# First layer of a three-part network: q from unshifted tokens, the shift added from a product with the kept q weights, and another order of the first loads

## The chip, the cores and the metric

The kernel runs on one core of one Trainium2 chip. The metric is the device time of one execution in microseconds (us). Before the change it is 1302.0 us, the median of 3 runs from 1301.07 to 1302.79. All tensors are float32; many products are made from a high part (fp32r) and a low part, the rest of the value. Engines are named as in the profile: PE multiplies, DVE is the vector engine, ACT the scalar engine, POOL is GpSimd, SP the engine whose queue issues most loads.

## What is computed

The whole is two network blocks over 256 tokens (four rows of 64) of width 1,024, with a context of 256 tokens. Only the first layer's head matters here:

```python
sh1_l, sc1_l, g1_l, sh2_l, sc2_l, g2_l = jnp.split(jax.nn.silu(c) @ ada_w[i] + ada_b[i], 6, axis=-1)
hl = modulate(rms_norm(xl, norm_mix[i]), sh1_l, sc1_l)
...
sh1_c, sc1_c, g1_c, sh2_c, sc2_c, g2_c = jnp.split((jax.nn.silu(c_ctx) @ ada_w[i] + ada_b[i])[None], 6, axis=-1)
hc = modulate(rms_norm(xc, norm_mix[i]), sh1_c, sc1_c)
...
yl, yc = even_mixer(hl, hc, ev_w_in[j], dn_conv[j], ...)
```

modulate multiplies the normalized tokens by one plus a scale and adds a shift; both are vectors of 1,024, one pair for the tokens and one for the context. The mixer multiplies the result by ev_w_in: its first 512 columns give q, for the tokens alone, the next 512 k and the next v, for tokens and context, then z and a pooling branch. q, k and v pass a convolution over three neighbours and a SiLU. A delta-rule mixer, expert layers and a second block follow.

## The kernel before, in words

Everything is written out by hand per engine: five programs (PE, SP, POOL, ACT, DVE) that meet at semaphores. Each engine runs its own list in order.

**Weights.** SP loads chunks of 1,024x512 (2 MB) in the order of the list `stream` (L441 to L473) into a ring of four slots; a chunk is issued when the slot's former one is released (`free_slot`, L1382). The stream begins with four modulation chunks of ada_w: chunks 0 and 1 give the shift, 2 and 3 the scale. Then q, k, a modulation chunk, v, two modulation chunks, z, the pooling weights, and the rest of the 24 modulation chunks. ACT's queue loads vectors, x (1 MB) and the context (1 MB) at L1597 to L1599; SP waits for both ahead of chunk 2 (L1434).

**Modulation.** `ada_mm` (L602) multiplies silu(c) and silu(c_ctx) by one chunk: eight matmuls of 128x512 into four partition groups. ACT copies the bank (`ada_copy`, L1677), `ada_turn` (L617) transposes the copy in four pieces, and DVE adds up the parts and the bias (`ada_bias`, L2188) into MOD. `ada_step` (L661) turns the last chunk, for which it waits for ACT's copy, and multiplies the next.

**Tokens.** ACT squares and sums x and the context (L1665) and makes a first root; DVE refines it (L2247 to L2250) and scales four tiles XN of 128 tokens (L2252); PE transposes them (L638 to L643), and DVE and ACT copy the banks to hT. DVE then multiplies x's half by the gain and adds the shift (L2268), ACT does the same for the context (L1701 to L1706). ACT writes the high part XHI1, DVE the low part XLO1 (`first_low`, L2272).

**Products.** A 512-column chunk has four quarters of 128 columns. The first two q quarters are multiplied in full precision from hT (L679). For every later quarter ACT writes a high part of the weights (`high`, L1580), DVE the low part (`split`, L2146), in two buffers in turn, and PE makes three products per 128 rows (L689 to L691):

```python
                        pe.matmul(b[:, 0:width], hi[:, k, :], XHI1[:, k, 0:width], start=k == 0, stop=False)
                        pe.matmul(b[:, 0:width], hi[:, k, :], XLO1[:, k, 0:width], start=False, stop=False)
                        mm = pe.matmul(b[:, 0:width], lo[:, k, :], XHI1[:, k, 0:width], start=False, stop=k == KD - 1)
```

k waits per row block for `first_split`, DVE's count of low parts. ACT copies each q, k or v bank into a convolution buffer CB (L1729), and DVE runs three operations per tile (L2297 to L2299), with one `split` ahead of each tile from the fourth on. PE runs (L721 to L729): four warm-up matmuls, q, transposes of meta and vectors (`late_vectors`, L651), a modulation step, k, a step, v, a step, z. Products for the gates read hT (L742). The mixer after that is a list of small steps (`mixer_steps`, L69) which all engines walk; it holds further modulation steps, of the kinds "ada" and "ada_product".

POOL makes constants and masks at the start and then waits for the mixer (L1515), where it multiplies by masks (L1533) and scales keys and values (L1537).

## Time and profile before

| | us |
|---|---|
| median of 3 runs | 1302.0 |
| lowest, highest | 1301.07, 1302.79 |
| the profiled execution, its time | 1303.09 |
| its span, first to last instruction | 1301.2 |
| its mean granted clock of PE | 0.943 |

Busy in the span: PE 1127.3 us, DVE 629.3, ACT 453.3, POOL 78.4. Times within the span count from its start. The granted clock is a share of 2.4 GHz: 1.00, or 0.50, which is 1.2 GHz. In a stretch's row, "DMA share" is the mean busy share of the core's 16 DMA engines. An idle time in brackets stands before an instruction, with what ended it.

### The profile page before, as it was taken

How to read it: one execution, taken by the hardware profiler on the slowest of the kernel's cores; microseconds unless marked ns; L12 is line 12 of the kernel's file. 1: busy time of each engine (PE TensorE's matmuls, PEld its weight loads, DVE VectorE, ACT ScalarE, POOL GpSimd, SP SyncE). 2: the span in 40 equal slices, each digit the busy share in tenths (PEclk: the TensorE clock that was granted, in tenths of full speed). 3: DMA queues.
4: the chain of work that ended last, by engine and by line, in shares of the span. 5: the costliest groups of instructions: out<-in, count | busy, mean ns of one | idle time of the engine just before them, and what ended most of it. 6: DMA issues, size and time to landing. Idle time of an engine off the chain costs nothing.

```text
span 1301.2 us, 19504 instructions
## 1 busy us (share of the span) xinstructions
PE 1127.3 (87%) x8166; PEld 841.6 (65%) x8166; DVE 629.3 (48%) x1168; ACT 453.3 (35%) x835; POOL 78.4 (6%) x118
## 2 busy tenths in 40 slices
PE   5899999999996756799999675669999999999898
PEld 3677758896842312269984231326999779999856
DVE  4655876656520201156753010114885489655584
ACT  3535534322410000044341000002664666533473
POOL 3000224540000000000000000000100000000000
PEclk8999999999997888799999888879999999999999
DMA  9937765119989999995878999999345305454100
GB/s 326 330 129 262 285 230 199 66 43 391 421 353 422 420 421 421 415 325 194 324 305 343 422 419 422 422 417 353 130 150 175 130 1 184 141 194 165 46 2 32
DMA packets 104187, 339.17 MB, mean 261 GB/s; under 512 B 7849, under 2 KB 10774, under 8 KB 81574
## 3 DMA queue, kind: packets, MB, share of 16 engines
q1 hardware_dynamic: 97408, 334.51, 66.3%
q10 hardware_dynamic: 6694, 3.43, 1.0%
q8 instruction: 65, 1.06, 0.3%
q14 instruction: 20, 0.16, 0.0%
HBM read 336.88 MB, written 1.05 MB: 260 GB/s over the span
## 4 chain that ended last, share of the span: by engine, by line
PE 60%; DMA 13%; SPq 11%; DVE 10%; ACT 4%; issue 2%; ACTq 0%; DVEq 0%
PE bank L712 8%; PE bank L714 8%; PE bank L713 8%; SPq L1409 7%; DMA weight_ring<-in_w_up_dram 5%; PE bank L1065 4%; SPq L1420 4%; PE bank L612 3%; DVE arena L2137 3%; DMA arena<-in_w_up_dram 3%; DMA arena<-in_w_gate_dram 3%; PE bank L689 2%; PE bank L570 2%; PE bank L690 2%; DVE weights_low L2137 2%
## 5 line engine op out<-in xcount | busy, mean ns | idle before, releaser
L2137 DVE TENSOR_TENSOR weights_low<-weight_ring,weights_high 128x1024 fp32r<-128x1024 f32 x150 | 183.5, 1225 | 146.5 <-ACT weights_high L1591 146.1
L1591 ACT ACTIVATE weights_high<-weight_ring 128x1024 fp32r<-128x1024 f32 x150 | 158.2, 1056 | 187.9 <-PE bank L714 173.6
L712 PE MATMUL bank<-input_high,weights_high 128*128 128x272 f32 (+1 forms) x672 | 195.3, 291 | 4.7 <-DVE input_low L2137 2.3
L714 PE MATMUL bank<-input_high,weights_low 128*128 128x272 f32 (+1 forms) x672 | 192.0, 286 | 0.0
L713 PE MATMUL bank<-input_low,weights_high 128*128 128x272 f32 (+1 forms) x672 | 191.5, 285 | 0.0
L2137 DVE TENSOR_TENSOR arena<-arena,bank 128x512 f32<-128x512 f32 (+1 forms) x38 | 24.6, 651 | 224.4 <-PE bank L1065 211.0
L712 PEld LDWEIGHTS bank<-input_high,weights_high 128*128 128x128 f32 x672 | 126.7, 189 | 9.1 <-issue 4.9
L714 PEld LDWEIGHTS bank<-input_high,weights_low 128*128 128x128 f32 x672 | 126.9, 189 | 0.0
L713 PEld LDWEIGHTS bank<-input_low,weights_high 128*128 128x128 f32 x672 | 126.7, 189 | 0.1
L712 PE MATMUL bank<-raw_high,weights_high 128*128 128x272 f32 (+1 forms) x320 | 92.5, 289 | 2.0 <-DVE weights_low L2137 2.0
L714 PE MATMUL bank<-raw_high,weights_low 128*128 128x272 f32 (+1 forms) x320 | 91.2, 285 | 0.0
L1065 PE MATMUL bank<-weight_ring,arena 128*32 128x512 f32 x448 | 64.0, 716 | 30.2 <-DMA weight_ring<-in_w_up_dram 17.2
L1065 PE MATMUL bank<-arena 128*32 128x512 f32 x384 | 55.8, 725 | 26.5 <-DMA arena<-in_w_up_dram 17.9
L713 PE MATMUL bank<-raw_low,weights_high 128*128 128x256 f32 (+1 forms) x256 | 72.9, 285 | 0.0
L2137 DVE TENSOR_TENSOR arena<-arena 128x272 f32<-128x272 f32 (+12 forms) x99 | 55.8, 570 | 22.7 <-ACT arena L1977 10.7
L712 PEld LDWEIGHTS bank<-raw_high,weights_high 128*128 128x128 f32 x320 | 60.1, 188 | 3.8 <-DVE weights_low L2137 3.2
L1065 PEld LDWEIGHTS bank<-weight_ring,arena 128*32 128x32 f32 x448 | 16.3, 129 | 71.1 <-issue 66.9
L714 PEld LDWEIGHTS bank<-raw_high,weights_low 128*128 128x128 f32 x320 | 60.3, 188 | 0.0
L2140 DVE SCALAR_TENSOR_TENSOR arena<-arena,vectors 128x272 f32<-128x272 f32 (+2 forms) x106 | 56.9, 539 | 2.9
L1065 PE MATMUL bank<-expert_slots,arena 128*32 128x512 f32 x192 | 34.2, 876 | 27.9 <-DMA expert_slots<-in_w_up_dram 18.0
L612 PE MATMUL bank<-weight_ring,silu_c 128*32 128x512 f32 x384 | 49.1, 631 | 10.5 <-DMA weight_ring<-in_ada_w_dram 10.5
L2140 DVE SCALAR_TENSOR_TENSOR residual<-bank,modulation,residual 128x256 f32<-128x256 f32 x80 | 36.1, 484 | 41.7 <-PE bank L991 25.3
(467 smaller groups left out, 1969.6 us busy)
## 6 DMA issues: line engine op xcount, KB each, us to landing
weight_ring<-in_ada_w_dram SPq DMA_DIRECT2D x24, 2048.0 KB, 10.2
weight_ring<-in_w_gate_dram SPq DMA_DIRECT2D x16, 2048.0 KB, 24.6
arena<-in_w_down_dram SPq DMA_DIRECT2D x16, 2048.0 KB, 32.7
arena<-in_w_gate_dram SPq DMA_DIRECT2D x12, 2048.0 KB, 21.4
arena<-in_w_up_dram SPq DMA_DIRECT2D x12, 2048.0 KB, 33.0
weight_ring<-in_w_up_dram SPq DMA_DIRECT2D x12, 2048.0 KB, 27.7
weight_ring<-in_even_w_in_dram SPq DMA_DIRECT2D x9, 2048.0 KB, 9.2
expert_slots<-in_w_up_dram SPq DMA_DIRECT2D x8, 2048.0 KB, 32.6
```

The source lines that it names most:

```text
L570: mm = pe.transpose(dst, src, ident[0:k, 0:k])
L612: mm = pe.matmul(b[j:j + 32, :], CS[:, 2 * k:2 * k + 32], w[:, k, :], start=k < 4, stop=k >= 4)
L689: pe.matmul(b[:, 0:width], hi[:, k, :], XHI1[:, k, 0:width], start=k == 0, stop=False)
L712: pe.matmul(b[:, 0:width], hi[:, k, :], high[:, k, t0:t0 + width], start=k == 0, stop=False)
L713: pe.matmul(b[:, 0:width], hi[:, k, :], low[:, k, t0:t0 + width], start=False, stop=False)
L714: mm = pe.matmul(b[:, 0:width], lo[:, k, :], high[:, k, t0:t0 + width], start=False, stop=k == KD - 1)
L1065: mm = pe.matmul(b[32 * e:32 * e + 32, :], XG[:, 2 * q + k, 32 * e:32 * e + 32], w[e][:, k if by_quarter else 2 * (q % 2) + k, :], start=q ...
L1409: sp.dma_start(dst, src).then_inc(landed[slot_of(cn)], 16)
L1420: sp.dma_start(dst.rearrange("p (e n) -> p e n", e=2), src).then_inc(landed[slot_of(cn)], 16)
L1591: act.activation(WHI[:, j % 2], quarter_of(j), ACT.Copy).then_inc(weights_high, 1)
L2137: return dve.tensor_tensor(out_, a, b, op)
L2140: return dve.scalar_tensor_tensor(out_, a, s, b, op0, op1)
```

## The change

The modulation chunks come in the order 2, 3, 0, 1, so the scale first; the stream becomes scale, scale, q, shift, shift, k, and then as before. x is loaded in two pieces by ACT's queue, the context in two by SP's, behind q and ahead of the first shift chunk. SP no longer waits for x and context.

x alone is normalized, transposed and multiplied by its gain. All four q quarters are multiplied in full precision from these unshifted tokens. Between them PE does the context's transposes and the two shift chunks. Then `shift_product` multiplies the shift by the q weights, which are still in their ring slot (it is released only there); ACT copies the bank to QBP, `shift_turn` transposes it, DVE sums to QB and adds it to the four q tiles in CB, ahead of the first convolution. The context gets its gain in one DVE operation. XHI1 (ACT, with the shift as a bias) and XLO1 (DVE) are made for both halves after the shift is known, with the first k quarter's weight parts ahead of row block 4. POOL adds the shift to hT itself in four operations of 128x1024 as soon as all low parts are written; only the gates' product waits for it. The modulation chunk that preceded k is multiplied behind k's first quarter. Three small loads of ACT's queue are issued later, behind XHI1.

Elsewhere, steps of the kind "ada_product" multiply first and turn the chunk before behind that, and the warm-up of three matmuls ahead of the output product moves ahead of the last turn.

```diff
-        ada_src = [cols(ada_w[i // 12], 512 * (i % 12)) for i in range(24)]
-        stream = ada_src[0:4]
+        ada_order = [2, 3, 0, 1] + list(range(4, 24))
+        ada_src = [cols(ada_w[i // 12], 512 * (i % 12)) for i in ada_order]
+        stream = []
         ev = ev_w_in[0]
         QKV = 3 * 512
-        ada_at = [0, 1, 2, 3]
+        ada_at = []
         W_EV = []
-        for src in ((ev, 0), (ev, 512), None, (ev, 1024), None, None, (ev, QKV), (ev, QKV + 512 + 16), None, None, None):
+        for src in (None, None, (ev, 0), None, None, (ev, 512), None, (ev, 1024), None, None, (ev, QKV), (ev, QKV + 512 + 16),
+                    None, None, None):
...
-            ada_mm()
-            for tt in range(2 * TT):
+            def token_turns(tt):
+
                 pe.wait_ge(tokens_ready, tt + 1)
                 for kh in range(2):
                     b = s_open() if tt % 2 else v_open()
-                    mm = transposes(b, [(b[:, k * P:k * P + P], XN[:, tt, (4 * kh + k) * P:(4 * kh + k + 1) * P]) for k in range(4)])
+                    mm = transposes(b, [(b[:, k * P:k * P + P], XN[tt][:, (4 * kh + k) * P:(4 * kh + k + 1) * P]) for k in range(4)])
                     (s_close if tt % 2 else v_close)(mm, ("tokens", tt))
-            for i in range(3):
+
+            def ada_turn_now():
+
+                pe.wait_ge(scalar_drained, ada["copied"])
+                ada_turn()
+
+            for tt in range(TT):
+                token_turns(tt)
+            for i in range(2):
+                warm(3)
                 ada_mm()
-                pe.wait_ge(scalar_drained, ada["copied"] - 1)
-                ada_turn()
-            pe.wait_ge(scalar_drained, ada["copied"])
-            ada_turn()
+                ada_turn_now()
...
-            def ada_step():
-
-                if ada["turned"] < ada["next"]:
-                    pe.wait_ge(scalar_drained, ada["copied"])
+            def ada_step(turn_behind=False):
+
+                copied, turned = ada["copied"], ada["turned"] < ada["next"]
+                if turn_behind:
+                    ada_mm()
+                if turned:
+                    pe.wait_ge(scalar_drained, copied)
                     ada_turn()
-                ada_mm()
+                if not turn_behind:
+                    ada_mm()
...
+            def unshifted_product(between):
+
+                cn = W_EV[0]
+                arrive(cn)
+                for m in range(4):
+                    b = s_open()
+                    for k in range(KD):
+                        if m == 0:
+                            pe.wait_ge(h_scaled, k + 1)
+                        mm = pe.matmul(b[:, 0:T], chunk(cn)[:, k, m * P:m * P + P], hT[:, k, 0:T], start=k == 0, stop=k == KD - 1)
+                    s_close(mm, ("qkv", m))
+                    between(m)
+
+            def shift_product():
+
+                cn = W_EV[0]
+                pe.wait_ge(shift_ready, 2)
+                shifts = MOD[:, 0, :, :].rearrange("p c r -> p (c r)")
+                b = s_open()
+                for k in range(KD):
+                    j = 32 * (k % 4)
+                    mm = pe.matmul(b[j:j + 32, :], shifts[:, 2 * k:2 * k + 32], chunk(cn)[:, k, :], start=k < 4, stop=k >= 4)
+                released[cn] = (scalar_filled, s_close(mm, "shift_parts"))
+
+            def shift_turn():
+
+                pe.wait_ge(scalar_drained, mark["shift_parts"])
+                b = v_open()
+                v_close(transposes(b, [(b[:, f * P:f * P + P], QBP[:, f * P:f * P + P]) for f in range(4)]), "shift_parts_turned")
...
+            def after_q(m):
+
+                if m == 1:
+                    for tt in (2, 3):
+                        token_turns(tt)
+                if m == 2:
+                    ada_mm()
+                if m == 3:
+                    ada_turn_now()
+                    ada_mm()
+                    ada_turn_now()
+
+            def after_k(m):
+
+                if m == 0:
+                    shift_turn()
+                    ada_step()
+
             warm(4)
-            first_product(0, 0, T, s_open, s_close, "qkv")
+            unshifted_product(after_q)
             late_vectors()
-            ada_step()
-            first_product(1, 4, 2 * T, s_open, s_close, "qkv")
+            shift_product()
+            first_product(1, 4, 2 * T, s_open, s_close, "qkv", between=after_k)
...
             pe.wait_ge(small_in, 16 * n_small)
+            pe.wait_ge(h_shifted, 4)
...
+                    ada_step(turn_behind=kind == "ada_product")
...
+            warm(3)
             pe.wait_ge(scalar_drained, ada["copied"])
...
-                if cn == 2:
-                    sp.wait_ge(x_in, 16)
-                    sp.wait_ge(ctx_in, 16)
+                if cn == 3:
+                    for i in range(TT):
+                        sp.dma_start(XIN[TT + i], ctx[0][i * P:i * P + P, :]).then_inc(ctx_in, 16)
...
+            then(pool.memset(MOD[:, 0, :, :], 0.0))
...
+            pool.wait_ge(first_split, 2 * KD)
+            for r in range(2):
+                for k in (0, 4):
+                    h = hT[:, k:k + 4, r * T:r * T + T]
+                    pool.tensor_tensor(h, h, last(MOD[:, 0, k:k + 4, r], T), ALU.add).then_inc(h_shifted, 1)
...
+            hidden_tokens(1)
+            for _ in range(2):
+                ada_copy()
+            act.wait_ge(edges_ready, 1)
+            conv_input(0, 1)
+            act.wait_ge(ctx_in, 16 * TT)
+            token_squares_of(1, context_squares)
+            conv_input(1, 1)
+            hidden_tokens(3)
+            conv_input(2, 1)
             ada_copy()
-            for tt in (1, 3):
-                for kh in range(2):
-                    b = take()
-                    drained(act.activation(hT[:, 4 * kh:4 * kh + 4, tt * P:tt * P + P], bank(b, 4, P), ACT.Copy))
-            for _ in range(3):
-                ada_copy()
-
+            conv_input(3, 1)
+            ada_copy()
+            b = take()
+            drained(act.activation(XH[:, :, 0:META], bank(b, KD, META), ACT.Copy))
+
+            act.wait_ge(shift_ready, 2)
+            act.wait_ge(context_scaled, 1)
+            scaled_tiles[0] += KD
             for k in range(KD):
-                scaled_tiles[0] += 1
-                act.wait_ge(h_scaled, scaled_tiles[0])
-                act.activation(XHI1[:, k, 0:T], hT[:, k, 0:T], ACT.Copy).then_inc(h_ready, 1)
+                if k == 4:
+                    high()
+                for r, done in enumerate((h_ready, context_high)):
+                    s = slice(r * T, r * T + T)
+                    act.activation(XHI1[:, k, s], hT[:, k, s], ACT.Identity, bias=MOD[:, 0, k, r:r + 1]).then_inc(done, 1)
+                if k == 1:
+                    b = take()
+                    drained(act.activation(QBP, b[:, :], ACT.Copy))
             high()
-            high()
-            for half in range(2):
-                ks = range(4 * half, 4 * half + 4)
-                for k in ks:
-                    act.activation(XHI1[:, k, T:2 * T], hT[:, k, T:2 * T], ACT.Identity, scale=gain[:, k, 1:2],
-                                   bias=MOD[:, 0, k, 1:2]).then_inc(context_high, 1)
-                act.wait_ge(context_high, 4 * half + 4)
-                for k in ks:
-                    h = hT[:, k, T:2 * T]
-                    act.activation(h, h, ACT.Identity, scale=gain[:, k, 1:2], bias=MOD[:, 0, k, 1:2]).then_inc(context_scaled, 1)
-            high()
+            for dst, src in small_src[:n_small]:
+                act.dma_start(dst, src, allow_slow_non_contiguous=True).then_inc(small_in, 16)
...
+            for t in range(4, 12):
+                act.wait_ge(conv_out, t - 3)
+                conv_input(t, 2)
+                high()
+                if t in (4, 7, 11):
                     ada_copy()
-                if t >= 3:
-                    silu_qkv(t - 3)
+                if t == 4:
+                    silu_qkv(0)
+                silu_qkv(t - 3)
...
+            def first_low(k, r, signal):
+
+                dve.wait_ge(signal, k + 1)
+                s = slice(r * T, r * T + T)
+                stt(XLO1[:, k, s], hT[:, k, s], MOD[:, 0, k, r:r + 1], XHI1[:, k, s].bitcast(F32), ADD, SUB).then_inc(first_split, 1)
...
+            token_roots(0)
+            for _ in range(2):
                 ada_bias()
-
             for r in range(2):
                 ins = stt(gain[:, :, r], MOD[:, 0, 8:16, r], 1.0, vec("norm_mix", 0, 8), ADD, MUL)
             then(ins)
             dve.wait_ge(vector_drained, n["v"])
-            dve.wait_ge(scalar_drained, mark[("tokens", 3)])
-
+            dve.wait_ge(scalar_drained, mark[("tokens", 1)])
             for k in range(KD):
                 h = hT[:, k, 0:T]
-                dve.tensor_scalar(h, h, gain[:, k, 0:1], MOD[:, 0, k, 0:1], MUL, ADD).then_inc(h_scaled, 1)
+                dve.tensor_scalar(h, h, gain[:, k, 0:1], None, MUL).then_inc(h_scaled, 1)
             dve.memset(CB[:, :, :, 0:1], 0.0)
             dve.memset(CB[:, :, :, T + 1:T + 2], 0.0).then_inc(edges_ready, 1)
 
-            def first_low(k, t0, signal):
-
-                dve.wait_ge(signal, k + 1)
-                tt(XLO1[:, k, t0:t0 + T], hT[:, k, t0:t0 + T], XHI1[:, k, t0:t0 + T].bitcast(F32), SUB).then_inc(first_split, 1)
-
+            token_roots(1)
+            dve.wait_ge(vector_drained, n["v"])
+            dve.wait_ge(scalar_drained, mark[("tokens", 3)])
+            h = hT[:, :, T:2 * T]
+            tt(h, h, last(gain[:, :, 1], T), MUL).then_inc(context_scaled, 1)
+            for half in range(2):
+                ada_bias(shift_ready, half + 1)
             for k in range(KD):
+                if k == 4:
+                    split()
                 first_low(k, 0, h_ready)
-            split()
-            split()
-            for k in range(KD):
-                first_low(k, T, context_scaled)
+                first_low(k, 1, context_high)
             split()
             vec_copies((1, 2))
             tt(gain_sq, vec("norm_final", 0, 8), vec("norm_final", 0, 8), MUL)
+            b = take()
+            parts = b[:, :].rearrange("p (f q s) -> p f s q", f=4, q=4)[:, :, 0, :]
+            drained(dve.reduce_sum(QB, parts, AX.X), True)
+            dve.wait_ge(scalar_drained, mark[("qkv", 3)])
+            v = CB[:, :, 0, 1:1 + T]
+            then(tt(v, v, last(QB, T), ADD))
 
             for t in range(12):
-                if t >= 3:
+                if t >= 4:
```

## Rows read from the trace of the kernel before

**Rows 1.** The page, first part: busy time, share of the span, instructions.

```profile
PE 1127.3 (87%) x8166; PEld 841.6 (65%) x8166; DVE 629.3 (48%) x1168; ACT 453.3 (35%) x835; POOL 78.4 (6%) x118
```

**Rows 2.** Chain of waits, 0 to 200 us: start, us, what.

```profile
12.47 22.66 DMA weight_ring<-in_ada_w_dram
35.18 3.13 PE bank L612 x16
```

**Rows 3.** Stretches: us, busy of each engine (x instructions), PE clock, DMA share, GB/s.

```profile
20.00:22.00 2.00, 2.00 (x11) 2.00 (x10) 1.06 (x2) 0.36 (x1) 0.00 (x0) 0.50 1.10 293
...
36.00:38.00 2.00, 2.00 (x12) 0.21 (x4) 0.00 (x0) 0.00 (x0) 0.00 (x0) 0.50 1.05 387
...
50.00:52.00 2.00, 2.00 (x19) 2.00 (x18) 0.97 (x3) 2.00 (x5) 0.00 (x0) 1.00 1.05 387
...
62.00:64.00 2.00, 2.00 (x10) 1.64 (x9) 1.93 (x4) 0.00 (x0) 0.00 (x0) 1.00 0.13 48
```

**Rows 4.** Timeline, 11 to 72 us: start, us, engine, instructions, idle before.

```profile
11.30 1.06 ACT L1665 ACTIVATE arena<-arena 128x1024 f32<-128x1024 f32 x1 [1.53 <-DMA arena<-in_ctx_dram]
11.31 0.69 DVE L2184 COPY residual<-bank 128x512 f32<-128x512 f32 x1 [0.16 <-PE bank L596]
...
14.09 0.17 DVE L2202 TENSOR_SCALAR arena<-arena 128x4 f32<-128x4 f32 x1 [2.08 <-ACT arena L1669]
...
15.09 2.74 DVE L2252 TENSOR_SCALAR arena<-arena 128x1024 f32<-128x1024 f32 x4
...
24.46 1.92 PE L612 MATMUL bank<-weight_ring,silu_c 128*32 128x512 f32 x16
...
40.07 0.66 PE L570 MATMUL bank<-ident,ada_partials 128*128 128x128 f32 x4 [0.75 <-ACT ada_partials L1681]
...
40.57 2.00 PE L578 MATMUL bank<-upper_then_ones 128*128 128x272 f32 x8
...
42.41 7.07 PE L679 MATMUL bank<-arena,weight_ring 128*128 128x256 f32 x32
...
55.26 0.37 SPq L1380 DMA_DIRECT2D weight_ring<-in_ada_w_dram  x1
...
71.94 1.23 DVE L2137 TENSOR_TENSOR weights_low<-weight_ring,weights_high 128x1024 fp32r<-128x1024 f32 x1 [2.40 <-ACT weights_high L1591]
```

**Rows 5.** The stretch of k's four quarters, columns as in rows 3.

```profile
58.87:81.36 22.49, 22.49 (x100) 18.14 (x97) 14.86 (x24) 7.85 (x12) 0.00 (x0) 1.00 0.47 173
```

**Rows 6.** Groups by form, 0 to 60 us: busy, mean ns, idle before.

```profile
L1591 ACT ACTIVATE weights_high<-weight_ring 128x1024 fp32r<-128x1024 f32 x4 | 4.1, 1045 | 0.0
L2137 DVE TENSOR_TENSOR weights_low<-weight_ring,weights_high 128x1024 fp32r<-128x1024 f32 x3 | 3.6, 1221 | 0.5 <-ACT weights_high L1591 0.5
...
L2140 DVE SCALAR_TENSOR_TENSOR arena<-arena,vectors 128x256 f32<-128x256 f32 x4 | 1.9, 485 | 0.1
...
L2297 DVE TENSOR_SCALAR arena<-arena,vectors 128x256 f32<-128x256 f32 x2 | 0.7, 348 | 0.0
```

**Rows 7.** Instructions of L1628, a copy with a bias: ns min/median/max, start of first and last.

```profile
L1628 ACT ACTIVATE input_high<-arena,modulation x8: 491/492/508, 571.8 to 574.6; 128x256 fp32r<-128x256 f32 x8
```

**Rows 8.** Timeline of DVE and POOL in the mixer, 204 to 244 us.

```profile
204.69 2.27 POOL L1533 TENSOR_TENSOR arena<-arena 128x512 f32<-128x512 f32 x2 [4.24 <-PE bank L854]
...
205.04 0.87 DVE L2137 TENSOR_TENSOR arena<-arena,backward_direction 128x48 f32<-128x48 f32 x1
...
242.88 1.34 DVE L2137 TENSOR_TENSOR arena<-arena,small 128x512 f32<-128x512 f32 x1
```

**Rows 9.** Instructions of L1537, POOL's multiplication by a broadcast vector.

```profile
L1537 POOL TENSOR_TENSOR arena<-arena,small x8: 1047/1050/1502, 229.9 to 286.2; 128x512 f32<-128x512 f32 x8
```

**Rows 10.** Chain of waits, 195 to 345 us.

```profile
196.00 0.60 ACT ada_partials L1681
...
200.18 0.44 PE bank L570 x4
...
320.60 0.60 ACT ada_partials L1681
```

More of the change, by code:

```diff
@@ L293, in build @@
         PICKD = in_arena("direction_head_picks", [P, 8], F32R, 23520)
[L294 to L295 removed]
+        XIN = [at(o, 2, 1024)[:, i, :] for o in (8192, 4096) for i in range(2)]
+        XN = [at(o, 2, 1024)[:, i, :] for o in (16640, 18704) for i in range(2)]
+        QBP = at(20752, 512)
         MIN = at(6144, 1024)
@@ L1754, in _ @@
             logs()
+            act.wait_ge(small_in, 16 * n_small)
+            act.activation(alog, alog, ACT.Exp)
             act.wait_ge(gate_args, 1)
```

109 lines of the change are left out of this document (45 added, 64 removed).

## The prediction

> **What bounds the kernel now.** I read the page first: TensorE (PE) is busy 87% of the span [rows 1]. The chain of waits gives the start: until 35.18 us it is nearly all transfers, at the last 22.66 us of modulation weights, then one modulation product of 3.13 us [rows 2]; from k's start on it is PE almost alone. In the stretches, DMA moves 387 GB/s while q is multiplied and falls to 48 GB/s at 62 us, so loads lead early and no longer after that [rows 3]. PE starts q at 42.41 us [rows 4] and k at 58.87 us [rows 5]. So the change can gain only by ending the k product sooner than now, at 81.36 us, where the 22.49 us of its four quarters end [rows 5]; what follows hangs on PE, VectorE (DVE) and ring slots that PE frees, with no slack in the chain, so I carry a shift at 81 us to the end one for one. All terms are set against the profiled execution, 1303.1 us (span 1301.2, some 1.9 around it); it lies 1.1 above the median of 1302.0, and I subtract that at the end. No change means within 0.2%, 2.6 us.
>
> **Start of q.** Now 10.5 MB (x, context, four modulation chunks) land between about 5 and 35.18 us: 2.87 us per MB. After the change x, two scale chunks and q are needed, 7.3 MB, so q lands at 26. The context (8.4 MB) follows at 29, the shift chunks at 35 and 41, k at 47. PE itself: DVE ends its x copies at 12.0 [rows 4], 1.0 of root work (14.09 to 15.09), 0.7 for a first normalized tile, then eight transposes twice at 0.11 each (1.8; four take 0.44 in the chain [rows 10]), warm-up matmuls (four now take 2.0, so three 1.5), a modulation product 1.92 (24.46), copy and turn 1.15, warm-up, product, copy again, then 2.3 from turn to q (40.07 to 42.41) [rows 4]. That adds up to about 26.5. I take **27**, 15.4 sooner than now. The clock is the risk: after an idle stretch of 4 us the product at 35.18 cost 3.13 instead of 1.92 and the granted clock was 0.50, 1.2 GHz [rows 2 to 4]. If PE is slow through this chain, q starts at 30.
>
> **From q to the shift.** All four q quarters are now multiplied in full precision: 16 products of 128x256 took 7.07 [rows 4], so 14.1. The first two end at 34.1. The context's squares on ScalarE (ACT) can start at 31 (it has landed, and q's first tile is copied first): 2.7 as now (11.30 to the seeds' end at 14.05), then 1.0 roots, 0.7 first tile, so PE waits about 1.4 and transposes 1.8. The two shift chunks are ready by then and cost 2 x 1.92; turns and the wait for a copy 1.6; meta and vectors 1.1. Sum: 27 + 14.1 + 1.4 + 1.8 + 3.8 + 1.6 + 1.1 = 50.8. The new product of the shift with q reads the same sizes as a modulation product, so 1.9: PE is through at **52.5**, and ACT sees the shift at 50.4. Here the early start is nearly spent: before, all of q was through at 55 (its ring slot's next load was issued at 55.26 [rows 4]).
>
> **The handover to k.** Now XHI1 and XLO1 of the context are made while q runs. After the change both halves wait for the shift. ACT makes sixteen 128x256 copies with a bias; one lasts 492 ns [rows 7], about 0.40 apart. The first four take 1.6; the copy of the shift's parts waits for PE (to 52.4) and takes 0.6; four more tiles 1.6; then the high part of the first k weights, 1.045, and DVE's low part, 1.22 [rows 6]. So k starts at **56.8**, against 58.9 now, with PE idle 4.5 before it. A modulation chunk that was multiplied ahead of k (1.92) now comes behind its first quarter with the shift's turn (0.44). It could load only when the shift product frees q's ring slot, at 52.4: now such a load issued at 55.26 has drained by about 62.3 [rows 3, 4], 7 us. So it is there at 60, before the quarter ends at 62.4. The v chunk queued behind it on SP needs 5.5 more, at 66: also in time. The second k quarter starts at 64.8 and ends at 70.4. With nothing else, k would end at 64.8 + 16.8 = 81.6, level with now.
>
> **The queue on DVE.** DVE ends the sixteen low parts at 60.8 (eight after 56.8, at 0.5 each [rows 6]). Ahead of the low part of the third k quarter stand, in its order: a split 1.2, vector copies and gains 0.6, the reduction 0.2, the addition of the shift to q (128x1024 with two SBUF inputs, 1.2 as the split), four convolutions of a 128x256 tile (one 0.35 and two 0.5, 1.31 together), and the split: 60.8 + 9.8 = 70.8. That is 0.4 behind PE, so there is no cover left on DVE. And GpSimd (POOL) starts its four additions to hT exactly at 60.8. Its queue is otherwise empty there and nobody needs them before the gates' product behind z, but they are not free. When POOL's 128x512 addition runs, a DVE operation with two SBUF inputs stands until it is over: 128x48 elements, started at 205.04, took 0.87 us and ended with the first of two POOL operations that fill 204.69 to 206.96; 128x512 took 1.34 at 242.88 [rows 8], where 128x1024 otherwise takes 1.22. POOL's form with a broadcast took 1.05 for 512 columns [rows 9]; for 1,024 I bound it by 1.05 and 2.1 and take 1.95, since the elements dominate. The engines then alternate: POOL 62.0 to 64.0 holds up the gains, its second to 66.0 the addition, its third to 69.2 and its fourth to 71.5 the first convolution. DVE's queue ends at 77.6 instead of 70.8. PE waits from 70.4 to 77.6, **7.2 us**. Bounds: nothing if the additions do not collide, 8 if all do in full.
>
> By the Trainium skill, "SBUF — State Buffer", section "Who interferes with whom", the second to issue fully blocks where DVE has two SBUF inputs and GpSimd reads SBUF; this trace agrees, with the 0.87 us above.
>
> **Clock.** PE then restarts after 7 us of idling. After the two gaps before, it worked at 0.50, still at 20 to 22 us (from 16.05 on) and at 36 to 38 us [rows 3]: 3.4 to 6 us each. I charge half of 5: 2.5. The earlier gap of 4.5 may slow k's first quarter by 1.5, but that is swallowed by the wait, since DVE's queue hardly hangs on it.
> So k ends at 77.6 + 5.6 + 2.5 + 5.6 = 91.3, **9.9 later**.
>
> **The moved turns and warm-up.** With the product ahead of the turn, the wait for the 0.60 copy at 196.00 disappears from the chain: gain 0.65 [rows 10]. At 320.60 the same copy now hides under the warm-up, but the product behind waits for DVE's split of the input anyway: 0.15 [rows 10]. The other turned steps show no wait for a copy: 0. POOL's memset of MOD takes 0.1 at the start, ahead of the constants' semaphore, while the first vectors are still loading: 0, and 0.1 if that cover were gone. The three small loads move from the first tokens to behind XHI1, at about 60 us; the gates' product behind z needs them: 0. The alog exponential (0.2) moves into a stretch where ACT is idle: 0.
>
> Sum: 1303.1 + 9.9 - 0.8 = 1312.2 in the profiled run's terms, **1311** as a median.
>
> **Rivals.**
> 1. No collision. POOL's four additions fall into DVE's gaps, or hold it for less than 1 us in all. Then k ends at 82 to 83.6: 81.6 + 0.4 for DVE, and 0 to 1.6 for a slow first quarter. Against 81.36 and minus 0.8: 1302 to 1303.5, say **1303**. For it: DVE idles 2.40 us before each split in the k stretch now (71.94) [rows 4]. Against: these exist because DVE is far ahead there; after the change it is behind.
> 2. It is faster: the early loads win. The mechanism is the handover: if PE is not kept by the order of its queue, the shift can be known when its last chunk has landed (41) plus product, copy and turn (3), at 44 instead of 50. PE's own list forbids that in full; but if q starts at 25 and the context's wait vanishes, 3.5 us come forward, and DVE's queue with them. Together with no collision: k ends at 78.1, 3.3 sooner, with the 0.8: **1298**. It decides when DVE's queue ends before 68. Against it: q's load alone gives 26.
> 3. Both clocks fall badly: q from 30 (3 us late) and the whole collision: **1314**.
> 4. The change doesn't do what it says: q would still start near 42, if its load waited for something. SP's list has no wait ahead of it but the first vectors and its slot is new, so I give this 2 in 100; it would cost the 15.4 us of the early start: **1326**.
>
> **Chances.** The collision: 0.64, and rival 3, its upper end, is 0.10 of that. No collision or hardly any (rival 1): 0.22, of which 0.16 lies within 0.2% and 0.06 above. Faster (rival 2): 0.12. Rival 4: 0.02. Slower by over 0.2%: 0.72; within: 0.16; faster: 0.12. The collision's own range is 1306 (POOL's additions at their lower bound of 1.05 each: DVE's queue ends at 74.8, k at 86.0 without clock loss) to 1315 (rival 3 with the upper bounds). To leave out no more than 2 in 10, the range reaches down to 1300.5, across the no-collision case.
>
> **What would show it.** q's first 128x256 product at 27, k's first at 57, MATMULs of k's third quarter after an idle stretch of PE of about 7 us that ends with weights_low on DVE; four POOL additions of about 2 us from 61 on, and DVE operations with two SBUF inputs stretched to end with them; granted clock 0.50 for some us from 77. It is wrong if DVE runs at its usual durations beside POOL, if PE's wait stands elsewhere (before k's first quarter, or for a modulation chunk), or if q starts after 30.

## The result and the profile after

The changed kernel takes 1311.7 us (median of 4 runs, 1308.5 to 1314.7) against 1302.0 (4 runs, 1301.07 to 1302.79): ratio 1.0078, 95% interval 1.0063 to 1.0092. It is slower. The profiled execution took 1313.08 us, with a span of 1311.3. Its runs lie further apart than those of before; the last experiments come back to that.

The page's busy times of the engines. Against [rows 1], TensorE (PE) is busy 9.7 us longer in a span that is 10.1 longer; GpSimd (POOL) 10.3 longer.

```profile
PE 1137.0 (87%) x8182; PEld 848.1 (65%) x8182; DVE 634.1 (48%) x1173; ACT 448.1 (34%) x828; POOL 88.7 (7%) x123
```

The start of the chain of waits (start, us, what), to be read against [rows 2]: the wait for the first load now ends at 26.4 us, with q's weights.

```profile
4.92 21.49 DMA weight_ring<-in_ev_w_in_dram
26.45 3.73 PE bank L712 x16
```

The timeline of PE from q to the end of k, against [rows 4, 5]. In these rows L712 is q, L724 the product of the shift, L694 the first of k's three products, L616 a modulation product. The last column is the idle time before the row and what ended it.

```profile
26.45 7.17 PE L712 MATMUL bank<-arena,weight_ring 128*128 128x256 f32 x32
...
50.40 1.92 PE L724 MATMUL bank<-weight_ring,modulation 128*32 128x512 f32 x16
56.83 0.80 PE L694 MATMUL bank<-first_input_high,weights_high 128*128 128x512 f32 x1 [4.51 <-DVE weights_low L2207]
...
65.82 1.92 PE L616 MATMUL bank<-weight_ring,silu_c 128*32 128x512 f32 x16
...
75.68 0.50 PE L694 MATMUL bank<-first_input_high,weights_high 128*128 128x512 f32 x1 [2.15 <-DVE weights_low L2207]
...
89.07 1.92 PE L616 MATMUL bank<-weight_ring,silu_c 128*32 128x512 f32 x16
```

q starts 16 us sooner, the shift product (L724) is through at 52.3, and k starts at 56.83 instead of 58.87 after 4.51 us without work. Its third quarter starts behind a second gap of 2.15 us; the modulation product behind k stands at 89.07. In the kernel before, the product of that place stood here:

```profile
81.89 1.93 PE L612 MATMUL bank<-weight_ring,silu_c 128*32 128x512 f32 x16
```

Both gaps end with VectorE's (DVE's) low part of k weights. DVE's timeline from the first quarter to the third split:

```profile
61.50 1.36 DVE L2207 TENSOR_TENSOR small<-vectors 128x8 f32<-128x8 f32 x1
65.93 0.18 DVE L2373 TENSOR_REDUCE small<-bank 128x4 f32<-128x16 f32 x1 [3.07 <-PE bank L574]
66.14 1.49 DVE L2207 TENSOR_TENSOR arena<-arena,small 128x1024 f32<-128x1024 f32 x1
67.67 1.87 DVE L2388 TENSOR_SCALAR arena<-arena,vectors 128x256 f32<-128x256 f32 x1
...
70.50 0.35 DVE L2388 TENSOR_SCALAR arena<-arena,vectors 128x256 f32<-128x256 f32 x1
...
74.41 1.22 DVE L2207 TENSOR_TENSOR weights_low<-weight_ring,weights_high 128x1024 fp32r<-128x1024 f32 x1
```

POOL's timeline over the same time is its four additions:

```profile
60.03 2.80 POOL L1574 TENSOR_TENSOR arena<-arena,modulation 128x1024 f32<-128x1024 f32 x1 [43.96 <-DVE first_input_low L2210]
62.80 1.89 POOL L1574 TENSOR_TENSOR arena<-arena,modulation 128x1024 f32<-128x1024 f32 x1
64.65 1.89 POOL L1574 TENSOR_TENSOR arena<-arena,modulation 128x1024 f32<-128x1024 f32 x1
66.51 2.88 POOL L1574 TENSOR_TENSOR arena<-arena,modulation 128x1024 f32<-128x1024 f32 x1
```

They fill 60.03 to 69.38, 9.35 us in all. Two take 1.89 us. The first and the last take 0.9 to 1.0 more: each starts while DVE is at an operation with two SBUF inputs (the split from 59.87 to 61.1, the sum of the shift to 67.63). In turn a DVE operation on eight columns takes 1.36 us beside the first addition, and the first convolution operation (L2388) takes 1.87 beside the last, until 69.54; its sisters, once POOL is done, take 0.35. Then the split and PE's restart.

The granted clock in stretches of PE (us, busy, clock, DMA share, GB/s), at k and at the mixer's end:

```profile
56.00:61.00 5.00, 4.17 (x10) 0.51 1.08 383
61.00:66.00 5.00, 5.00 (x24) 0.81 1.00 318
66.00:71.00 5.00, 5.00 (x30) 1.00 0.99 375
71.00:76.00 5.00, 2.85 (x12) 1.00 0.13 50
76.00:81.00 5.00, 5.00 (x16) 0.66 0.20 39
...
318.00:320.00 2.00, 2.00 (x16) 0.73 1.05 397
320.00:322.00 2.00, 2.00 (x11) 0.50 1.03 407
322.00:324.00 2.00, 2.00 (x12) 0.50 1.02 403
324.00:326.00 2.00, 2.00 (x13) 0.56 1.03 412
```

The clock falls to 0.50 (1.2 GHz) behind each of the two gaps, as forecast for the second. It is also there at the mixer's end, where the stretches of before show 1.00:

```profile
318.00:320.00 2.00, 2.00 (x21) 1.00 1.02 397
320.00:322.00 2.00, 1.28 (x14) 1.00 1.02 410
```

The account of this profile against that of before: +7.2 up to the product behind k (89.07 against 81.89); +2.6 from there to the permutation of the mixer's output (335.86 against 326.03, so +9.8 in all); +0.3 behind that. The permutations, in the changed kernel and then in the kernel before:

```profile
335.86 1.45 PE L1001 MATMUL bank<-ident,arena 16*32 16x16 f32 x32
```

```profile
326.03 1.45 PE L946 MATMUL bank<-ident,arena 16*32 16x16 f32 x32
```

The +7.2 is the change at work. The +2.6 is a mixture that experiments have to take apart.

### The profile page after: what moved, and what is told of

The parts are those of the page before. It is cut to its first block, busy times and chain, and to the rows that moved or that the text cites. A ratio compares the mean times of both kernels' runs of the same rounds, so it can differ in the third digit from the quotient of the medians.

```text
span 1311.3 us, 19540 instructions
## 1 busy us (share of the span) xinstructions
PE 1137.0 (87%) x8182; PEld 848.1 (65%) x8182; DVE 634.1 (48%) x1173; ACT 448.1 (34%) x828; POOL 88.7 (7%) x123
## 4 chain that ended last, share of the span: by engine, by line
PE 61%; DMA 12%; DVE 10%; SPq 10%; ACT 4%; issue 2%; ACTq 0%; DVEq 0%
PE bank L747 8%; PE bank L749 8%; PE bank L748 7%; SPq L1463 7%; DMA weight_ring<-in_w_up_dram 5%; PE bank L1119 4%; SPq L1474 3%; DVE arena L2207 3%; PE bank L616 3%; DMA arena<-in_w_up_dram 3%; DMA weight_ring<-in_w_down_dram 2%; PE bank L1170 2%; PE bank L574 2%; DVE weights_low L2207 2%; PE bank L694 2%
## 5 line engine op out<-in xcount | busy, mean ns | idle before, releaser
L1119 PE MATMUL bank<-weight_ring,arena 128*32 128x512 f32 x448 | 64.5, 720 | 31.7 <-DMA weight_ring<-in_w_up_dram 18.8
L1119 PE MATMUL bank<-arena 128*32 128x512 f32 x384 | 54.3, 707 | 26.1 <-DMA arena<-in_w_up_dram 17.7
L2207 DVE TENSOR_TENSOR arena<-arena 128x272 f32<-128x272 f32 (+12 forms) x101 | 58.6, 587 | 24.0 <-ACT arena L2047 10.7
L1119 PEld LDWEIGHTS bank<-arena 128*32 128x32 f32 x384 | 14.2, 126 | 59.5 <-issue 57.7
## 6 DMA issues: line engine op xcount, KB each, us to landing
weight_ring<-in_w_gate_dram SPq DMA_DIRECT2D x16, 2048.0 KB, 24.9
```

The costliest lines, as they stand in the source:

```text
L1119: mm = pe.matmul(b[32 * e:32 * e + 32, :], XG[:, 2 * q + k, 32 * e:32 * e + 32], w[e][:, k if by_quarter else 2 * (q % 2) + k, :], start=q ...
L2207: return dve.tensor_tensor(out_, a, b, op)
```

## The experiments

The theory after the result: k is late for two things that work together, POOL's additions that hold DVE ahead of the third split, and the idle time and lower clock at the handover. Rivals: POOL's additions lie in DVE's own waits and cost nothing; or the lower clock is the whole of it. Two measures serve here. **H** is the distance from k's first product to the modulation product behind k (before 58.87 to 81.89, 23.0; after 56.83 to 89.07, 32.2). **M** is the distance from there to the output's permutation (before 244.1; after 246.8). Both leave the start of the kernel out. A part of H, from k's first product to the first of its third quarter, repeats best: it is 18.85 us in all four profiles of kernels whose code up to there is the changed one's (this one and e5, e8, e9 below), while H as a whole is 32.2, 30.7, 32.1 and 33.2 in them.

**e1: POOL held back.** One wait makes POOL's additions start after the convolutions of q and k; the additions themselves stay.

```
             pool.wait_ge(first_split, 2 * KD)
+            pool.wait_ge(conv_out, 8)
```

> The changed kernel with one more wait for POOL: its four additions to hT start only after the eighth convolution, in the v stretch, where DVE idles. Theory (the additions hold DVE's queue): in the changed kernel the addition of the shift to q took 1.49 us and the first convolution's first operation 1.87 instead of 1.2 and 0.35, so DVE's queue ends 1.8 us sooner; PE's wait before k's third quarter falls from 2.2 to under 0.5 us, and the clock does not fall there (another 1.4): k ends at 85.3 instead of 88.7, and the time falls by 3 to 4 us to about 1308. Rival (DVE's queue is simply too long, POOL costs nothing): the wait stays at 2 us and the time at 1311.

Measured: 1305.65 us (1303.11 to 1312.39, 10 runs), ratio 1.0037, interval 1.0023 to 1.0051. The second gap is gone but for 0.4 us; PE's waits from 50 to 92 us (total, times, longest) are

```profile
PE bank L694 <- DVE weights_low L2208: 4.9, 2, 4.5
```

and DVE's convolution operations have their usual mean again, 0.35 (after: 0.73 over the same four):

```profile
L2389 DVE TENSOR_SCALAR arena<-arena,vectors 128x256 f32<-128x256 f32 x4 | 1.4, 349 | 0.0
```

H is 28.9 (58.05 to 86.93), 3.3 less. Of the 3.3, 1.8 lie ahead of the third quarter (17.07 instead of 18.85) and 1.6 behind it, where the clock stays up. Moved to 92 us, POOL's work (91.99 to 100.43) holds DVE as before: a split takes 2.36 us there instead of 1.23, and a convolution operation of 512 columns 2.12 instead of 0.48.

```profile
91.99 8.44 POOL L1575 TENSOR_TENSOR arena<-arena,modulation 128x1024 f32<-128x1024 f32 x4 [75.71 <-DVE arena L2211]
...
96.32 2.36 DVE L2208 TENSOR_TENSOR weights_low<-weight_ring,weights_high 128x1024 fp32r<-128x1024 f32 x1 [4.81 <-ACT weights_high L1653]
98.60 2.12 DVE L2389 TENSOR_SCALAR arena<-arena,vectors 128x512 f32<-128x512 f32 x1
```

But DVE had been idle for 4.81 us ahead of that split, and PE waits for nothing from 80 to 112 us. So the collision is real, and where DVE has slack it costs no time. By the ratios, holding POOL back takes away 0.25 to 0.41 of the 0.62 to 0.78% of loss (the two series of the changed kernel), about half.

**e2: no idle PE ahead of k.** Nine warm-up products bridge the handover; POOL stays where the change has it.

```
             shift_product()
+            warm(9)
             first_product(1
```

> The changed kernel with nine warm-up matmuls behind the shift product, which fill PE's 4.5 us of idling ahead of k. Theory: k's first quarter runs at full clock, 5.6 instead of 8.6 us, so the turn of the shift's parts comes at 62.9 instead of 65.5; but then POOL's additions (60 to 69.4) stand in front of more of DVE's queue, whose end hardly moves (76 to 77 us), so PE's wait before the third quarter grows to 5 to 6 us and the time stays within 1 us of the changed kernel's 1311. Rival (the losses add up): PE's 3 us are gained in full, about 1308. Second rival (the slow quarter has another cause than the idling): it still takes 8.6 us, and nothing changes.

Measured: 1312.0 us (1309.51 to 1315.55, 6 runs), ratio 1.0087, interval 1.0071 to 1.0103: nothing gained. The first quarter runs at the full clock, so the reduction on DVE comes sooner and meets more of POOL's work. DVE's timeline:

```profile
62.96 1.37 DVE L2208 TENSOR_TENSOR small<-vectors 128x8 f32<-128x8 f32 x1
64.63 0.18 DVE L2374 TENSOR_REDUCE small<-bank 128x4 f32<-128x16 f32 x1 [0.30 <-PE bank L574]
64.84 2.40 DVE L2208 TENSOR_TENSOR arena<-arena,small 128x1024 f32<-128x1024 f32 x1
67.27 1.87 DVE L2389 TENSOR_SCALAR arena<-arena,vectors 128x256 f32<-128x256 f32 x1
69.17 2.52 DVE L2211 SCALAR_TENSOR_TENSOR arena<-arena,vectors 128x256 f32<-128x256 f32 x2
```

and PE, ahead of the third quarter:

```profile
76.80 0.79 PE L694 MATMUL bank<-first_input_high,weights_high 128*128 128x512 f32 x1 [4.57 <-DVE weights_low L2208]
```

The time won in the first quarter is waited away ahead of the third: from k's first product to there it is 18.50 us, 0.35 less than in the changed kernel. H is 31.7 (58.30 to 89.97), within the 30.7 to 33.2 of the changed kernel's profiles. Against the usual durations (0.17, 1.23, 0.35, 1.01) DVE lost 5.4 us here, 4.2 of it behind the reduction; in the changed kernel's profile it was 3.0, and 1.8. That the clock is the whole of it is refuted.

**e3: both edits together** (e1's wait and e2's warm-up).

> Both edits of the two kernels before: POOL's additions later and nine warm-up matmuls ahead of k. Theory (the two losses hide each other, together they give all): first quarter 5.6 us, DVE's queue at usual durations, its end at 70.8, PE's wait 0.4, k ends at 82.0 against 88.7 in the changed kernel: 6.7 us less, 1305. Rival (no interplay): the sum of the two single gains. If k ends at 82 and the time is still over 1306, the rest was lost later, at the end of the mixer.

Measured: 1303.84 us (1302.05 to 1310.69, 11 runs), ratio 1.0019, interval 1.0008 to 1.0031. H is 26.1 (59.47 to 85.54): 3.3 from POOL and 2.8 more from the warm-up. The 2.8 lie ahead of the third quarter (14.26 against e1's 17.07), where the warm-up brought 0.35 while POOL was in the way. The parts do not add; the second counts only once the first is gone. What H still has over before's 23.0 is mainly the modulation product and turn that now stand inside k (1.9 + 0.5), and the wait of 0.4 ahead of the third quarter.

**e4: the kernel before with nothing but the moved turns and the moved warm-up.**

```
             def ada_step(turn_behind=False):
...
+                if turn_behind:
+                    ada_mm()
                 if turned:
                     pe.wait_ge(scalar_drained, copied)
                     ada_turn()
+                if not turn_behind:
+                    ada_mm()
```

> The kernel before with only the moved turns and the moved warm-up of three (products of the kind ada_product ahead of the turn, warm-up ahead of the last turn). My step gave these 0.8 us of gain. In the changed kernel's trace two consecutive products at 200 us stand 2.4 instead of 3.2 us apart, but at the end of the mixer the clock fell to 0.50 from 318.5 to 324.6 us and 3.5 us were lost. Theory (the clock's fall there is a matter of its phase, not of the moved turns): 1301, 0.5 to 1 less than before. Rival (the moved turns open the idling or the weak stretch that lets the clock fall): 1304 or more, with the granted clock at 0.50 around 312 to 318 us.

Measured: 1301.99 us (1300.12 to 1303.11, 11 runs), ratio 0.9996, interval 0.9988 to 1.0005. M is 242.3 instead of 244.1 (82.67 to 324.99), but the profile of before has its own stretch of low clock inside M,

```profile
172.00:176.00 4.00, 3.31 (x19) 0.96 1.02 390
176.00:180.00 4.00, 3.97 (x23) 0.61 0.02 6
```

so the turns' own part is smaller than 1.8; the times can't resolve it.

**e6: the first quarter's parts early.** After e3, 4.4 us of warm-up still stand between the shift product and k. Here POOL is held back as in e1, ScalarE rounds the first k weights before the shift's evictions, and DVE splits them between the two shift biases. The split of the third quarter's weights also moves, one tile forward: ahead of the last q tile's convolution instead of behind it.

```
             conv_input(3, 1)
+            high()
             ada_copy()
...
-            for half in range(2):
-                ada_bias(shift_ready, half + 1)
+            ada_bias(shift_ready, 1)
+            split()
+            ada_bias(shift_ready, 2)
...
-                if t >= 4:
+                if t == 3 or t >= 5:
                     split()
```

> This kernel is the changed one with POOL's additions held back as in e1_pool_later, and the first quarter of the k weights rounded (ScalarE) and split (VectorE) ahead of the shift product's own evictions, so that TensorE has no idle before k. Theory (what stands between the shift product and k costs about 4.5 us of waiting, and the clock that falls after it a further 3 us): k's first product follows the shift product at about 52.5 us without an idle stretch, its first quarter takes 6 to 7 us instead of 8.6, k ends at 79 to 80.5 us (after: 88.7, before: 81.4), the ada product behind k starts about 3 us ahead of e3_both's with the same first ada product, and the time is 1299 to 1302. Rival (VectorE's queue bounds: the reductions and additions put behind the split come too late for the convolution and the quarters behind it): the wait comes back ahead of the third or fourth quarter with 2 us or more, and the time is 1303 to 1306, as e3_both's 1303.8.

Measured: 1300.33 us (1298.33 to 1307.27, 12 runs), ratio 0.9991, interval 0.998 to 1.0003. In PE's timeline k follows the shift product at once:

```profile
52.11 1.92 PE L724 MATMUL bank<-weight_ring,modulation 128*32 128x512 f32 x16
54.08 0.47 PE L694 MATMUL bank<-first_input_high,weights_high 128*128 128x512 f32 x1
```

H is 27.4 (ScalarE paces the first quarter), but k starts 35.4 us behind the first modulation product instead of 40.2 (39.8 in e8 below). The expectation's 52.5 for k's start held only relative to that start, which lay 2 us later in this profile (18.70 against 16.66). No wait for DVE came back ahead of the later quarters, so the rival falls. PE now waits 0.77 us at another place, for the load of the modulation product at 62.23. Against e3 the median is 3.5 us less; against e1, from which it differs by this edit alone, 5.3.

**e7: e6 with warm-up products ahead of the first tokens**, for that start.

```
+            warm(3)
             for tt in range(TT):
                 token_turns(tt)
```

> This kernel is e6_first_quarter_early with one more group of warm-up products ahead of the first product of the turns, so that the granted clock has less of an idle stretch at the start. Theory (the first ada product lies at 16.7 us in one profile and at 18.2 to 19.6 in three others because the clock is lower in the first stretches of those, and this makes the spread of the times): the first ada product comes at 16.5 to 17, the time is 1 to 2 us under e6_first_quarter_early and the distance from its fastest to its slowest run is smaller. Rival (the phase of the clock is not set by what the engine does there): the first ada product lies where it lay, 17 to 19.6, and time and spread are as e6_first_quarter_early's within 0.5 us.

Measured: 1300.06 us (1297.62 to 1301.88, 11 runs), ratio 0.9986, interval 0.9977 to 0.9995. The first modulation product is at 16.87 and k's first product at 52.25, as the theory has it; e10 below, with the same warm-up, has 16.77, while of the eight profiles of the changed kernel and its variants without it one has 16.66 and seven 18.13 to 19.65. The spread from fastest to slowest is 4.3 us instead of 8.9, but the median moved by 0.3 only, and the output's permutation lies at 324.30, where e6 has 324.33: of the 2.1 us that it is ahead behind k (79.36 against 81.50), the profile gives 0.5 back by 298 us (its clock is 0.60 from 172 to 176) and 1.6 at the mixer's end, both in stretches of low clock that e6's does not have. The second (PE, columns as above):

```profile
306.00:310.00 4.00, 3.16 (x20) 0.92 1.05 394
310.00:314.00 4.00, 4.00 (x26) 0.65 1.02 407
```

**e8: the changed kernel once more.**

> The changed kernel as it is, once more. Theory (its 1311.7 holds about 3 us of lowered clock at the mixer's end that is not there in each run): a median of 1309 to 1312 with runs from 1308 to 1315; a profile whose granted clock from 310 to 340 us is 1.00 has its mixer's output product at 329 to 331 and a time of 1308 to 1310; one with the clock lowered there is 2.5 to 3 us longer. Rival (the drop of the clock at the mixer's end belongs to the changed order and comes each time): the stretches 318 to 326 show 0.50 to 0.75 again, the output product lies at 332 to 334, and the time is 1311 to 1313.

Measured: 1309.74 us (1308.05 to 1312.34, 6 runs), ratio 1.0062, interval 1.005 to 1.0075, profiled at 1308.35. Its clock stays up at the mixer's end:

```profile
318.00:320.00 2.00, 2.00 (x18) 1.00 1.07 403
...
324.00:326.00 2.00, 2.00 (x14) 1.00 1.01 403
```

M is 242.6 against 246.8. Of the 4.2, 3.2 lie at the mixer's end (from the modulation product near 308 to the permutation 24.9 instead of 28.1), and 1.0 near 180 us, where the first profile has 0.80 and 0.77 and this one 1.00. The output product starts at 330.18, within the expectation's 329 to 331. So the drop at the mixer's end is not a fixed cost of the changed order; it comes in some executions.

This second profile also shows how the two gaps of k trade:

```profile
58.48 0.80 PE L694 MATMUL bank<-first_input_high,weights_high 128*128 128x512 f32 x1 [4.51 <-DVE weights_low L2207]
...
65.50 0.60 PE L574 MATMUL bank<-ident,arena 128*128 128x128 f32 x4
...
77.33 0.49 PE L694 MATMUL bank<-first_input_high,weights_high 128*128 128x512 f32 x1 [3.64 <-DVE weights_low L2207]
```

The first quarter took 7.0 us instead of 8.5, the second gap 3.64 instead of 2.15, and the third quarter begins 18.85 us behind k's start in both, 6.30 behind the end of POOL's work in both (69.38 and 71.03). So in these two it is the end of POOL's work that sets it, whatever the first quarter takes.

**e9 and e10: two warm-up products in PE's 0.97 us of waiting ahead of the mixer's end**, in the changed kernel and in e7.

```
+                    if i == 0:
+                        warm(2)
                     pe.wait_ge(ones_ready, i + 1)
```

> The changed kernel with two warm-up products (4 rows in the profile, about 1.0 us) in the 0.97 us for which TensorE waits for ScalarE ahead of the first L876 of the mixer's end. Theory (the lowered clock at the mixer's end in the changed kernel's profile, 3 us long, comes of that idle stretch, in those runs whose phase is unlucky): the profile shows 1.00 from 310 to 330 us, from the ada product behind k to the output's permutation it is 242.5 to 243 us (after: 246.8 with the drop, e8_after_again: 242.6 without), and the slower half of the runs (1311 to 1315 in the two series of the changed kernel) falls by 1 to 2 us, median 1308 to 1309. Rival (the drops come from elsewhere, the 1 us of idle has no part in them): the spread of 1308 to 1314 and the median of 1309.7 to 1311.7 stay, and the clock falls in one of the stretches behind 310 us again in some of the runs.

> e7_warm_at_the_start with the same two warm-up products ahead of the mixer's end, where its profile shows the clock at 0.65 from 310 to 314 us. Theory: the drop goes, the output's permutation lies at 322.5 to 323 instead of 324.3 in the profile, and the time is 1298 to 1299, about 1.6 us under e7_warm_at_the_start. Rival (the drop moves to the next place of the kernel where TensorE idles): the permutation lies at 322.7 but the time stays at 1300.

e9: 1311.37 us (1309.47 to 1313.62, 5 runs), ratio 1.0077, interval 1.0064 to 1.009. Its profile has the clock at 1.00 from 310 to 332 us, but the median did not fall: the theory fails for the time. M is 243.8; the stretch near 180 us took its extra 1.0 here. e10: 1298.74 us (1297.25 to 1302.15, 11 runs), ratio 0.9981, interval 0.9972 to 0.9989. Its permutation lies at 322.38, as the theory gave, and the median is 1.3 under e7's. Yet the profiled run was e10's slowest, 1302.15, and spent 978.0 us behind the permutation, where e7's spent 974.0. With 5 to 11 runs each, I take e10's 1.3 as likely and e9's null as not excluding 1 us. The gap of 0.97 us stands in all eight profiles of the changed kernel and its variants without this warm-up, and the clock falls behind it in two (after, e7); in the other six it stays at 1.00. So the gap alone does not decide it; what does stays open.

**e5: the changed kernel with the turns and the warm-up put back.**

> The changed kernel with the moved turns and the moved warm-up put back as they were before. Theory (moved turns and warm-up gain 1.1 us between 200 us and the mixer's end and cost nothing): from the ada product behind k to the output's permutation 243.5 to 244.2 us (before: 244.1, e8_after_again: 242.6), and the time is about 1 us over e8_after_again's 1309.7, 1310.5 to 1311.5. Rival (on the whole the moved turns bring nothing, as e4_before_with_turns' ratio of 0.9996 says): 1309.0 to 1310.2.

Measured: 1311.33 us (1307.62 to 1312.4, 5 runs), ratio 1.0076, interval 1.0063 to 1.009. M is 243.4 (88.66 to 332.10), so in profiles with the clock up at the mixer's end the moved turns bring 0.9 us (243.4 against e8's 242.6; e2, e3, e6 and e10 have 242.6 to 242.8). In the times that is lost among runs that differ by 5.

This profile also bears on the clock at k. Its second gap is 3.37 us, yet the clock stays up behind it, where that of the changed kernel's first profile falls behind 2.15:

```profile
78.00:80.00 2.00, 2.00 (x11) 1.00 0.00 0
80.00:82.00 2.00, 2.00 (x10) 1.00 0.45 93
```

H is 30.7 here for that reason. So of e1's 3.3 us only the 1.8 ahead of the third quarter are safely the collision's; the 1.6 behind it can be missing with the collision in place.

## Why the prediction held, and which terms were off

The direction, the mechanism and the total held (1311 forecast, 1311.7 and 1309.7 measured in two series). The total is partly luck: two terms of the sum were too large, and something that was not in it filled the place.

- **q's start and the way to the shift**: forecast 27 and 52.5; 26.45 and 52.3 in the trace. Right, but for a slip of 0.2 in the adding up (50.8 + 1.9 is 52.7).
- **The handover**: k at 56.8 behind 4.5 us of idle PE; 56.83 and 4.51. Right. e6 shows what this step was worth: with the first quarter's parts made early, k starts 4.5 to 4.8 us sooner.
- **The clock in k's first quarter**: forecast as a cost that the wait behind it swallows. It was larger than the 1.5 given (8.5 us for a quarter of 5.6), and still it was swallowed: e8's shorter first quarter and e2's, at the full clock, moved the start of the third quarter by 0 and 0.35, counted from k's start. Without the collision it is not hidden; from e1 to e3 it costs 2.8.
- **The collision**: right in kind, in place and in its releaser, and mis-sized. The forecast held DVE for 6.8 us behind the split at 60.8 and had PE wait 7.2; PE waited 2.15 (3.64 in e8). Two things shortened it. The slow first quarter put off the reduction to 65.93, so that POOL's second addition and most of its third ran while DVE had nothing to do (62.86 to 65.93). And even in e2, where the reduction came at 64.63, DVE lost 4.2 us behind it and PE waited 4.6: three operations were held there, for 1.2 to 1.5 us each, none for an addition's whole length. The addition itself was near the forecast's 1.95: 1.89 where it did not wait. The forecast's sum for DVE's queue without the collision has a slip (60.8 + 9.8 is 70.6, not 70.8, and the items listed add up to 9.6); its result, PE 0.4 us ahead of DVE, is what e1 and e3 show, 0.41. From k's first product to its third quarter that made 18.85 us, where the forecast had 20.8.
- **The clock after the second gap**: forecast 2.5; the last two quarters took 12.85 instead of 11.2, so 1.65. Over the four profiles of the same code it is 1.7, 1.6, 0.1 and 2.6, so the clock's fall there is not a fixed cost. The 1.95 of the collision and the 0.85 here are the difference between the 9.9 forecast for k and the 7.2 measured.
- **The moved turns**: forecast 0.8; 0.9 by the profiles of e5 and e8. No comparison of times shows it by itself.
- **Not in the sum**: slow stretches that differ from one execution to the next. At a low clock: 3.2 us at the mixer's end in the profiled run, 1.0 near 180 us (before has one like it at 176). And up to 3 at the start, where, over the profiles of the changed kernel and its variants, the first modulation product lay between 16.66 and 19.65 us. The sixteen transposes ahead of it took 1.97 us in the profiled run and 3.68 in e9; the granted clock is below 1.00 there in e2, e5 and e6 but reads 1.00 in e1, e3, e8 and e9, so for these four the clock is not shown as the cause. The first of these stretches is why this profile's +10.1 agrees with a forecast whose parts say +9.1.

Rival 1 (no collision) is what e1 and e3 made by hand. Its 1303 is e3's 1303.8, with the first quarter's clock kept up as well; without that it was 1305.7, above its upper figure, since a slow first quarter costs 2.8 and not up to 1.6. Neither removes the collision itself; they move it to where PE does not wait for DVE. Rival 2 (faster) had the handover as what decides, and that holds: with POOL later and k's first parts early, e6 is level with the kernel before. e10, with four groups of edits beyond the change, is 1298.7 against 1301.4 for the kernel before beside it, and so the fastest here; its warm-up products at the start and at the mixer's end were not tried on the kernel before.

By the Trainium skill, "SBUF — State Buffer", section "Who interferes with whom", a DVE instruction with two SBUF inputs contends with a GpSimd instruction that reads SBUF, whichever of the two engines issues first holds the shared ports for its whole instruction while the other is fully blocked, and a `tensor_scalar` may take these ports as well. The traces agree in both directions: the sum of the shift with two SBUF inputs went from 1.23 to 2.40 in e2, the first convolution operation, a TENSOR_SCALAR, from 0.35 to 1.87, and POOL's addition from 1.89 to 2.80 where DVE's split had started 0.16 us ahead of it.

## What to carry to other kernels

When a load comes 15 us sooner, ask which engine's queue then decides the handover, and make the first parts of the next product before the work that the early load brings; here that was worth 3.5 us of the time (e6 against e3), and the early load without it brought no gain (e3, 1.0019). Work on GpSimd that nobody waits for isn't free while VectorE is the engine that PE waits for: order it to a stretch where VectorE has slack, with a semaphore that already exists. It will hold VectorE there too (2.8 us in e1), and cost no time. Two costs in one chain hide each other, so an experiment that removes only one (the clock: 0.35 us) may show little of what it is worth when the other is gone (2.8).

## What the runs showed of the hardware

- An addition of 128x1024 with a broadcast operand took 1.89 us on POOL, and 2.80 to 2.88 where a DVE operation stood in its way. Four took 9.35 to 9.40 us at k, with two such waits, and 8.44 at 92 us, with one; DVE lost 3.0 to 5.4 us beside them at k and 2.8 at 92 us. So both engines lost, DVE more.
- The same program has slow stretches in other places in each execution: at the start, at k's third quarter, near 180 us and at the mixer's end, each worth 1 to 3 us. The clock fell behind an idle time of 0.97 us in two of eight profiles, and did not fall behind one of 3.37 us in e5. Such stretches are of the size of the differences between runs of the changed kernel, and a profile of one execution holds its own draw of them. A change of 1 us is not to be read off two profiles unless the granted clocks are laid beside each other, stretch by stretch, and the durations of the same products as well: at the start of four profiles the products were slow at a granted clock of 1.00.
